# Small attention products over 128 zero-filled rows instead of 64 or 15, in a two-block transformer kernel

**Trace summary.** One profiled execution on the slowest core, in us unless ns is written; L12 is line 12 of the kernel. 1 busy time (PEld: TensorE's weight loads), 2 busy tenths in 40 slices (PEclk: granted clock), 3 DMA queues, 4 the chain that ended last, 5 costly groups with the idle time before them and its releaser, 6 DMA issues.

```text
span 2289.7 us, 26996 instructions
## 1 busy us (share of the span) xinstructions
PE 2248.2 (98%) x10472; PEld 1862.9 (81%) x10472; DVE 1279.9 (56%) x1571; ACT 1046.1 (46%) x1358; POOL 46.7 (2%) x79
## 2 busy tenths in 40 slices
PE   8999999999999999999999999989999999999996
PEld 6877888888888888888888888878888888888885
DVE  6654656545445454444465655577566565665455
ACT  5544564544444344334444556335444444444332
POOL 2000000000000000010000000000000000000000
PEclk9999999999999999999999999999999999999998
DMA  9532537655555555566665444755555555555752
GB/s 307 196 123 93 179 129 275 212 184 191 175 202 189 195 185 185 197 211 205 217 200 168 165 144 151 259 173 192 185 185 168 181 171 181 179 173 181 260 198 87
DMA packets 224900, 426.49 MB, mean 186 GB/s; under 512 B 8139, under 2 KB 43155, under 8 KB 223792
## 3 DMA queue, kind: packets, MB, share of 16 engines
q1 hardware_dynamic: 217312, 396.59, 51.1%
q0 software_dynamic: 7216, 28.41, 3.7%
q10 hardware_dynamic: 288, 0.34, 0.0%
HBM read 415.85 MB, written 8.40 MB: 185 GB/s over the span
## 4 chain that ended last, share of the span: by engine, by line
PE 96%; DVE 2%; ACT 1%; issue 0%; DMA 0%; SPq 0%; ACTq 0%
PE bank L377 30%; PE bank L379 29%; PE bank L378 29%; PE bank L393 1%; PE bank L1989 1%; PE bank L1971 1%; PE bank L1723 1%; DVE wlo L358 0%; ACT whi L352 0%; DVE X L1494 0%; PE bank L2058 0%; PE bank L2057 0%; PE bank L2056 0%; PE bank L1978 0%; PE bank L2037 0%; DVE X L1493 0%
## 5 line engine op out<-in xcount | busy, mean ns | idle before, releaser
L358 DVE TENSOR_TENSOR wlo<-raw,whi 128x1024 fp32r<-128x1024 f32 x752 | 907.3, 1218 | 782.7 <-ACT whi L352 778.8
L352 ACT ACTIVATE whi<-raw 128x1024 fp32r<-128x1024 f32 x752 | 783.0, 1055 | 665.6 <-PE bank L379 656.8
L377 PE MATMUL bank<-whi,T1H 128*128 128x512 f32 (+1 forms) x2144 | 846.2, 395 | 10.5 <-DVE wlo L358 10.5
L379 PE MATMUL bank<-whi,T1L 128*128 128x512 f32 (+1 forms) x2144 | 834.6, 389 | 0.0
L378 PE MATMUL bank<-wlo,T1H 128*128 128x512 f32 (+1 forms) x2144 | 834.2, 389 | 0.0
L377 PEld LDWEIGHTS bank<-whi,T1H 128*128 128x128 f32 x2144 | 404.2, 189 | 93.8 <-issue 10.0
L379 PEld LDWEIGHTS bank<-whi,T1L 128*128 128x128 f32 x2144 | 404.0, 188 | 84.4
L378 PEld LDWEIGHTS bank<-wlo,T1H 128*128 128x128 f32 x2144 | 404.5, 189 | 80.1
L377 PE MATMUL bank<-whi,T2bH 128*128 128x512 f32 x352 | 137.3, 390 | 0.0
L379 PE MATMUL bank<-whi,T2bL 128*128 128x512 f32 x352 | 137.0, 389 | 0.0
L378 PE MATMUL bank<-wlo,T2bH 128*128 128x512 f32 x352 | 136.9, 389 | 0.0
(11 more groups left out here) (367 smaller groups left out, 1561.0 us busy)
## 6 DMA issues: line engine op xcount, KB each, us to landing
raw<-in_ret_w_in SPq DMA_DIRECT2D x64, 1024.0 KB, 4.9
raw<-in_w_ffn_gate SPq DMA_DIRECT2D x44, 1024.0 KB, 5.1
raw<-in_w_ffn_up SPq DMA_DIRECT2D x44, 1024.0 KB, 5.1
raw<-in_w_ffn_down SPq DMA_DIRECT2D x44, 1024.0 KB, 5.1
raw<-in_attn_w_in SPq DMA_DIRECT2D x40, 1024.0 KB, 5.0
raw<-in_w_in SPq DMA_DIRECT2D x39, 1024.0 KB, 4.9
raw<-in_ret_w_in SPq DMA_DIRECT2D x64, 512.0 KB, 4.4
raw<-in_ret_w_out SPq DMA_DIRECT2D x32, 1024.0 KB, 5.0
```

The source lines that it names most:

```text
L352: eng.activation(whi[:, s, :, :n], raw[:, c % RAWS, HALF * hf:HALF * (hf + 1), :n], ACT.Copy).then_inc(hi_ready, 1)
L358: eng.tensor_tensor(wlo[:, s, :, :n], raw[:, c % RAWS, HALF * hf:HALF * (hf + 1), :n], whi[:, s, :, :n].bitcast(F32), ALU.subtract).then_i ...
L377: eng.matmul(o, TH[:, kt, xs], whi[:, s, t, :n], start=first and t == 0, stop=False)
L379: m = eng.matmul(o, TL[:, kt, xs], whi[:, s, t, :n], start=False, stop=last and t == HALF - 1)
```

**Old kernel.**

| | before |
|---|---|
| time, median of 3 | 2291.94 us |
| profiled execution, its own time | 2291.48 us |
| profiled execution, span | 2289.7 us |
| TensorE busy, matmuls | 2248.2 us (98%) |
| TensorE weight loads busy | 1862.9 us (81%) |
| VectorE busy | 1279.9 us (56%) |
| ScalarE busy | 1046.1 us (46%) |
| GpSimd busy | 46.7 us (2%) |
| chain that ended last, share on TensorE | 96% |
| granted TensorE clock, mean | 0.994 |

**Reference program.**

```python
# sparse attention: 15 compressed keys (n), selected and window keys (s), heads of d = 64
s_c = jnp.einsum('btgrd,bngd->bgrtn', q, kc) * scale + rel_bias_heads(dist_c, rel_table)
o_cmp = jnp.einsum('bgrtn,bngd->btgrd', p_c, vc)
s_s = jnp.einsum('bgrtd,bgtkld->bgrtkl', qblk, ksel) * scale + b_s
s_w = jnp.einsum('btgrd,bsgd->bgrts', qblk, kw) * scale + rel_bias_heads(d_w, rel_table)
# stick-breaking attention
z = jnp.einsum('bthd,bshd->bhts', q[:, qs:qe], k[:, :qe]) * scale
log_beta = jax.nn.log_sigmoid(z)
log_1m = jnp.where(mask, log_beta - z, 0.0)
tail = lax.cumsum(log_1m, axis=3, reverse=True) - log_1m
a = jnp.where(mask, jnp.exp(log_beta + tail), 0.0)
```

**Patch.** Queries of one head stand in their own 64 partitions of a 128-partition tile, with zeros in the other 64, so that the product can read all 128 partitions of the keys of two heads. The tiles for the compressed values and their probabilities get 128 partitions, zeros beyond the 15. GpSimd fills the zeros. An eviction of transposed queries becomes two, one for each half of the partitions. Some tiles move to other addresses, and some semaphores are merged.

```diff
-    dqT = at("dqT", MS + 20 * KB, [P, 4, T])
+    dqZ = [at("dqZ0", R0, [P, 4, T]), at("dqZ1", MS + 28 * KB + 512, [P, 4, T])]
-    qT = at("qT", MS + 28 * KB + 512, [P, 4, T])
+    qZ = at("qZ", PJ + 12 * KB, [P, NH, T])
-    PcT = at("PcT", R0 + 22 * KB, [NCMP, 2 * NH, P])
+    PcT = at("PcT", R0 + 22 * KB, [P, 2 * NH, P])
-    VRC = at("VRC", R0 + 5632, [NCMP, NG, HD])
+    VRC = at("VRC", R0 + 5632, [P, NG, HD])
...
+        pool.memset(qZ[:, :, :], 0.0).then_inc(pad_ready, 1)
...
+        pool.memset(PcT[:, :, :], 0.0).then_inc(pad_ready, 1)
+        pool.memset(VRC[:, :, :], 0.0).then_inc(pad_ready, 1)
+        pool.wait_ge(kc_T, 1)
+        for n in range(2):
+            pool.memset(dqZ[n][:, :, :], 0.0).then_inc(pad_ready, 1)
...
             if p == 31:
+                act.wait_ge(pad_ready, 1)
                 for j in range(J):
                     act.wait_ge(qk_T, j + 1)
-                    act.activation(qT[:, :, j * P:(j + 1) * P], bank[6 + j].rearrange("p (r t) -> p r t", r=4), ACT.Copy).then_inc(qkT_out, 1)
+                    for g in range(NG):
+                        gs = slice(HD * g, HD * g + HD)
+                        act.activation(qZ[gs, 4 * g:4 * g + 4, j * P:(j + 1) * P], bank[6 + j][gs, :].rearrange("p (r t) -> p r t", r=4),
+                                       ACT.Copy).then_inc(qkT_out, 1)
...
-                    dst = (dqT, dkT)[n // 2][:, :, (n % 2) * P:(n % 2 + 1) * P]
-                    act.activation(dst, bank[4 + n % 2].rearrange("p (r t) -> p r t", r=4), ACT.Copy,
-                                   scale=HD ** -0.5 if n < 2 else 1.0).then_inc(dT_out, 1)
+                    js, src = slice((n % 2) * P, (n % 2 + 1) * P), bank[4 + n % 2].rearrange("p (r t) -> p r t", r=4)
+                    if n == 0:
+                        act.wait_ge(pad_ready, 5)
+                    if n < 2:
+                        for k in range(2):
+                            hs = slice(HD * k, HD * k + HD)
+                            act.activation(dqZ[k][hs, :, js], src[hs, :, :], ACT.Copy, scale=HD ** -0.5).then_inc(dT_out, 1)
+                    else:
+                        act.activation(dkT[:, :, js], src, ACT.Copy).then_inc(dT_out, 2)
...
-            mm(o[:, 0:P], qT[gs, r, 0:P], kT[gs, kind, P:T], start=True, stop=True)
-            mm(o[:, P:3 * P], qT[gs, r, P:T], kT[gs, kind, :], start=True, stop=True).then_inc(s_full, 1)
+            mm(o[:, 0:P], qZ[:, h, 0:P], kT[:, kind, P:T], start=True, stop=True)
+            mm(o[:, P:3 * P], qZ[:, h, P:T], kT[:, kind, :], start=True, stop=True).then_inc(s_full, 1)
...
-            mm(o[:, 0:T], dkT[hs, k // 2, 0:P], dqT[hs, k // 2, :], start=True, stop=False, skip_group_check=True)
-            mm(o[:, T:T + P], dkT[hs, k // 2, P:T], dqT[hs, k // 2, P:T], start=False, stop=False,
+            mm(o[:, 0:T], dkT[:, k // 2, 0:P], dq[:, k // 2, :], start=True, stop=False, skip_group_check=True)
+            mm(o[:, T:T + P], dkT[:, k // 2, P:T], dq[:, k // 2, P:T], start=False, stop=False,
...
-                        m = mm(o, qT[gs, r, j * P:(j + 1) * P], kcT[gs, 0:NCMP], start=True, stop=True)
+                        m = mm(o, qZ[:, h, j * P:(j + 1) * P], kcT[:, 0:NCMP], start=True, stop=True)
```

More of the change, by code:

```diff
@@ L153, in two_blocks @@
     WT = at("WT", R0 + 18 * KB, [P, NH, P])
-    PcT = at("PcT", R0 + 22 * KB, [NCMP, 2 * NH, P])
+    PcT = at("PcT", R0 + 22 * KB, [P, 2 * NH, P])
     zd = at("zd", R0 + 22 * KB, [P, J, 4, 2, HD])
     z1 = at("z1", PJ + 4 * KB, [P, J, W])
-    z2 = at("z2", MS + 28 * KB + 512, [P, J, W])
+    z2 = at("z2", R0 + 14 * KB, [P, J, W])
     cwB = at("cwB", MS + 8 * KB, [P, 3, W])
@@ L277, in two_blocks @@
     par_out, par_ps, vrow_sb = sem("par_out"), sem("par_ps"), sem("vrow_sb")
-    vscr, bias_in = sem("vscr"), sem("bias_in")
+    bias_in = sem("bias_in")
     zd_ready, msk_in = sem("zd_ready"), sem("msk_in")
@@ L291, in two_blocks @@
     conv_c = sem("conv_chain")
-    cw_in, shift_in, z_conv, ob_ready, gg_in, g_sq, g_ms, g_rs, mixed_ready = (
-        sem(x) for x in ("cw_in", "shift_in", "z_conv", "ob_ready", "gg_in", "g_sq", "g_ms", "g_rs", "mixed_ready"))
+    cw_in, z_conv, ob_ready, gg_in, g_sq, g_ms, g_rs, mixed_ready = (
+        sem(x) for x in ("cw_in", "z_conv", "ob_ready", "gg_in", "g_sq", "g_ms", "g_rs", "mixed_ready"))
+    pad_ready = sem("pad_ready")
     gF_in, xg2, x1_sq, ms2, rs2 = (sem(x) for x in ("gF_in", "xg2", "x1_sq", "ms2", "rs2"))
@@ L307, in two_blocks @@
         sem(x) for x in ("r_rot", "r_T", "r_Tout", "r_S", "r_SM", "r_out", "r_ms", "r_rs", "r_norm", "r_og", "r_TL", "r_vH", "r_prod", "r_SMH"))
-    ln2_in, x4_ready, out_st = sem("ln2_in"), sem("x4_ready"), sem("out_st")
+    x4_ready, out_st = sem("x4_ready"), sem("out_st")
     class Chain:
@@ L557, in _ @@
         pool.wait_ge(vrow_sb, 1)
-        pool.dma_start(scr_bias.rearrange("(h c) -> h c", h=NH), vrow[:, :]).then_inc(vscr, 16)
-        pool.wait_ge(vscr, 16)
+        pool.dma_start(scr_bias.rearrange("(h c) -> h c", h=NH), vrow[:, :]).then_inc(bias_in, 16)
+        pool.wait_ge(bias_in, 16)
         pool.dma_start(bias[:, :, :], bass.AP(scr_bias.tensor, 0, [[1, P], [W, NH], [1, 384]])).then_inc(bias_in, 16)
@@ L573, in _ @@
         pool.wait_ge(z_conv, 3)
[L574 to L577, removed]
+        pool.dma_start(z1[1:P, :, :], Bh[0:P - 1, :, :]).then_inc(cw_in, 16)
+        pool.dma_start(z1[0:1, 1, :], Bh[P - 1:P, 0, :]).then_inc(cw_in, 16)
+        pool.dma_start(z2[2:P, :, :], Bh[0:P - 2, :, :]).then_inc(cw_in, 16)
+        pool.dma_start(z2[0:2, 1, :], Bh[P - 2:P, 0, :]).then_inc(cw_in, 16)
         pool.wait_ge(tb_done, TB["out1"])
@@ L633, in _ @@
         pool.wait_ge(tb_done, TB["ret"] + 2 * RH)
-        pool.dma_start(lnG2[:, :], spread(A["ln_gain_2"][1], D)).then_inc(ln2_in, 16)
-        pool.dma_start(lnB2[:, :], spread(A["ln_bias_2"][1], D)).then_inc(ln2_in, 16)
+        pool.dma_start(lnG2[:, :], spread(A["ln_gain_2"][1], D)).then_inc(ln_in, 16)
+        pool.dma_start(lnB2[:, :], spread(A["ln_bias_2"][1], D)).then_inc(ln_in, 16)
         for b in range(FB):
@@ L680, in out1_block @@
             if dst is Bc:
-                act.wait_ge(vscr, 16)
+                act.wait_ge(bias_in, 16)
             for j in range(J):
@@ L734, in mix_at @@
                 act.activation(kcT[:, 0:NCMP], bank[7][:, 0:NCMP], ACT.Copy).then_inc(kcT_out, 1)
-                act.activation(VRC[:, :, :], bank[7][0:NCMP, P:2 * P].rearrange("p (g d) -> p g d", g=NG), ACT.Copy).then_inc(kcT_out, 1)
+                act.wait_ge(pad_ready, 3)
+                act.activation(VRC[0:NCMP, :, :], bank[7][0:NCMP, P:2 * P].rearrange("p (g d) -> p g d", g=NG), ACT.Copy).then_inc(kcT_out, 1)
                 act.activation(VR[:, :, :, :], bank[5].rearrange("p (k j d) -> p k j d", k=2, j=J), ACT.Copy).then_inc(kcT_out, 1)
@@ L742, in mix_at @@
                     act.wait_ge(pc_T, n + 1)
-                    act.activation(PcT[:, 4 * n:4 * n + 4, :], bank[6 + n % 2][0:NCMP, :].rearrange("p (u t) -> p u t", u=4), ACT.Copy).then_inc(pcT_out, 1)
+                    act.activation(PcT[0:NCMP, 4 * n:4 * n + 4, :], bank[6 + n % 2][0:NCMP, :].rearrange("p (u t) -> p u t", u=4), ACT.Copy).then_inc(pcT_out, 1)
             for n in range(2):
@@ L1161, in mix_at @@
                 dve.wait_ge(cs_full, 1)
-                dve.wait_ge(bias_in, 16)
+                dve.wait_ge(bias_in, 32)
                 for g in range(NG):
@@ L1229, in mix_at @@
             if p == CONV:
-                dve.wait_ge(cw_in, 16)
-                dve.wait_ge(shift_in, 64)
+                dve.wait_ge(cw_in, 16 * 5)
                 tt(yb[:, :, :], z2[:, :, :], rep(cwB[:, 0, :], 0, J), MUL).then_inc(conv_c, 1)
@@ L1488, in ln_end @@
             dve.wait_ge(ln_rs, layer)
-            dve.wait_ge(gain_in, 32)
+            dve.wait_ge(gain_in, 32 * layer)
             for n in range(FB * J):
@@ L1669, in _ @@
         ln_block("out3", X4, xr4, xr4_in, FB - 1, 8)
-        ln_end(X4, 2, ln2_in, lnG2, lnB2, x4_ready, lambda n: None)
+        ln_end(X4, 2, ln_in, lnG2, lnB2, x4_ready, lambda n: None)
     @block.tensor
@@ L1697, in scores @@
             h, kind = u // 2, u % 2
-            gs, r, o = slice(HD * (h // 4), HD * (h // 4 + 1)), h % 4, ubank(u)
+            o = ubank(u)
             if u >= 2:
                 pe.wait_ge(s_max, u - 1)
-            mm(o[:, 0:P], qT[gs, r, 0:P], kT[gs, kind, P:T], start=True, stop=True)
-            mm(o[:, P:3 * P], qT[gs, r, P:T], kT[gs, kind, :], start=True, stop=True).then_inc(s_full, 1)
+            mm(o[:, 0:P], qZ[:, h, 0:P], kT[:, kind, P:T], start=True, stop=True)
+            mm(o[:, P:3 * P], qZ[:, h, P:T], kT[:, kind, :], start=True, stop=True).then_inc(s_full, 1)
         def prob_T(u):
@@ L1729, in stick_z @@
         def stick_z(k):
-            hs, o = slice(HD * (k % 2), HD * (k % 2 + 1)), zbank(k)
+            o, dq = zbank(k), dqZ[k % 2]
             if k == 0:
-                pe.wait_ge(dT_out, 4)
```

(8 more changed lines are left out.)

**After the run.** The kernel now needs 0.52% less time.

The kernel after takes 2279.38 us (median of 4 runs, 2279.17 to 2279.64) against 2291.66 us before (2290.54 to 2292.04, 4 runs): a ratio of 0.9948, 95% interval 0.9936 to 0.9960, or 12.3 us less. The profiled execution has a span of 2277.4 us, 12.3 us less than before.

The account below looks back on a forecast made before the run. The prediction took TensorE to set the pace (busy 98% of the span); gains of 2.4 + 3.0 + 2.4 less 1.1 us for evictions made 6.7 us less, 2285 us, range 2280.5 to 2289.5.

Parts of the forecast that it names:

- Where the gain lies: First projection: the mixers' small products between large weight products cost TensorE their full time, unless another engine paces that stretch.
- The price of the values: 15-row products of the compressed values, two to a head: about 0.15 us each with the way back, 2.4 us gained.
- the scores and stick-breaking units: Small 64-row products on TensorE: ten score units gain 3.0 us, eight stick-breaking units 8 x 0.30 = 2.4 us.
- The reason given: Short products on TensorE: entry, inner step and exit each cost about 0.10 us extra, as if a weight load lay bare.
- Ten of sixteen score units: Scores: the first six run while ScalarE and VectorE pace each other, so ten count, 3.0 us instead of 4.8 us.
- The split evictions: Transposed query banks: doubled evictions lose 1.1 us at the stick-breaking queries, behind ScalarE; the other queries have slack.
- The compressed scores: Products of 15 columns: gain nothing, because they wait for their weights at any height.

**Why the prediction found the place and only half the gain.**

**The main cause of the measured 12.3 us** is that TensorE no longer changes between products of 128 rows and products of 64 or 15 rows. Each change cost 0.15 to 0.20 us: among added products, blocks of twelve took 2.87 us at 128, 64 and 15 rows alike, one change with each, and products of alternating heights 0.417 us each, which makes 0.22 us a product at any height and 0.19 us a change. In the stage that it touches, the kernel loses 80 of them (2 in each of 16 score units, 4 in each of 8 heads' values, 2 in each of 8 stick-breaking units), 12 where another engine sets the pace; the other 68 gave 3.4 + 4.9 + 3.1 = 11.4 us, 0.17 us each. (Two more, around the compressed scores, gave nothing.) The split evictions took 1.5 us back, and stretches of half clock that the trace before has and the trace after has not make 2.6 us. With all the small products short again, and everything else of the change kept, the kernel took 2292.69 us, as long as before (ratio 1.0007, interval 0.9997 to 1.0016) where the change has 0.9948.

**Where the gain lies: right.** The prediction counted scores, values and stick-breaking products, on TensorE's path, and left the rest of the span alone; the two traces differ there.

**The price of the values: the step that failed.** The prediction set "about 0.15 us each, 16 x 0.15 = 2.4 us" for the 15-row products: 0.35 us from the start of a short pair of instructions to the next start, against 0.28 us for a tall pair, and as much again for the way back. The 0.28 us was a quarter of the duration of eight tall instructions (1.10 us), which runs on under the next product; from their start to that of the next product it is 0.92 us, 0.23 us a pair. And each of these short products stands alone between tall ones, so each brings two whole changes, one in and one out, 0.31 us and not 0.15. A head's block shrank from 2.64 to 2.03 us, 8 x 0.61 = 4.9 us, and with the values alone back at 15 rows the kernel took 2284.94 us, 5.6 us more than with the change, of which 4.9 us lie at the values. This term is 2.5 us of the 5.6 us by which the forecast of 6.7 us fell short; the scores and stick-breaking units are 1.1 us of it, and the clock, which the prediction left out, is 2.6 us, while the evictions and the compressed scores take 0.5 us off again.

**The reason given: half right.** The prediction read three gaps of 0.10 us at entry, inner step and exit as a bare weight load of each short product. In blocks of one height there is no such gap, a product takes 0.22 us there. What looked like an inner gap belongs to the change: behind it the first weight load begins with its own matmul and not ahead of it. For a unit whose short products stand together the three gaps sum to nearly the right price (0.30 us predicted, 0.34 us for scores and 0.39 us for stick-breaking units measured); for lone products the reading fails. Putting the two 15-row products of a head next to each other, with just as many of them, took 0.28 us off a head.

**Ten of sixteen score units: the number right.** Six units lie in a stretch that ScalarE and VectorE pace, 23.1 us long before and after. They are the second to the seventh, not the first six, because the first unit still stands ahead of that stretch; TensorE's wait for transposed probabilities grew there from 1.9 to 3.4 us. Scores and stick-breaking units alone put back at 64 rows cost 6.8 us, and 10 x 0.34 + 8 x 0.39 = 6.5 us. The prediction had 5.4 us for the two.

**The clock: put at nothing.** Before, the granted clock was half, 1.2 GHz, for 3.4 us behind the first head's values, and 1.6 us went with it. It stayed at 2.4 GHz there with the change, and also with either kind of product alone put back to short; with both short it fell again at the same place. But with the scores and stick-breaking products alone over 64 rows it fell at 126.1 us instead, and with the 15-row products of each head set next to each other at 125.4 us. Up to 162 us that last kernel runs the same products on TensorE as the kernel with the change, whose trace has no such stretch:

```profile
125.00:130.00 5.00, 5.00 (x16) 3.91 (x16) 3.39 (x10) 2.30 (x3) 0.00 (x0) 0.66 0.00 0
```

```profile
125.00:130.00 5.00, 5.00 (x27) 4.20 (x27) 2.76 (x8) 2.30 (x3) 0.00 (x0) 1.00 0.00 0
```

So the same products can run with such a stretch or without it, and that the change saved these 1.6 us, or the 1.0 us of half clock in the second block, is not shown; as far as these runs tell, it may be luck. A slice of the page does not show 3.4 us; a table by stretches of 5 us does. Why the clock fell at 165 us is open: in the 10 us from 150 us on, ahead of the drop, TensorE was busy for 83% before and for 70% after, so idleness alone does not explain it. Without the 2.6 us the gain would be 9.7 us, about 2282 us by this estimate.

**The split evictions: right in kind, small in size.** 1.1 us were counted for the stick-breaking queries, and the four half-height evictions took 2.44 us where two took 1.09 us, with TensorE waiting 1.68 us for split weights where it waited 0.17 us: 1.5 us. The doubled eviction of the other queries had slack, as said: ahead of the compressed scores the two traces run within 0.1 us of each other.

**The compressed scores: no gain, as said,** and a little less than none. These 32 instructions of 15 columns took 3.48 us, before 3.25 us; from the large product in front of them to the one behind it is 3.72 us, before 3.57 us. Why the two changes that went there brought nothing is open.

So the sum 2.4 + 3.0 + 2.4 - 1.1 = 6.7 us should have been 3.1 + 3.4 + 4.9 - 1.5 - 0.1 = 9.8 us for what the change does to the products and evictions, and 2.6 us of clock on top make 12.4 us, of 12.3 measured.

**What to carry to other kernels.**

Count the changes of contraction height in TensorE's program, not the short products: each change between 128 rows and 64 or 15 cost 0.15 to 0.20 us here, and short products in a row cost what tall ones cost (0.22 us with 128 columns). Fill the short operand with zeros up to 128 rows where it stands alone among tall products, or set the short ones next to each other, which needs no zeros and saved 0.28 us for two changes. Then see what the filling costs the engine that writes the tiles: an eviction over half the partitions took no less than one over all (2.44 us for four, 1.09 us for two), and where that engine also feeds TensorE, part of the gain goes back.

**What the runs showed of the hardware that was not expected.**

TensorE's granted clock fell while the profile has it busy without a pause. In the run with the 96 added products it ran at 2.4 GHz through some 20 us of small products, and halved half way through the mixed pairs: from one start to the next 0.417 us, then 0.72 us (80.40 to 81.12), with TensorE busy all the time.

```profile
80.40 0.80 PE L1913 MATMUL bank<-cst 128*128 128x128 f32 x2
81.12 0.79 PE L1912 MATMUL bank<-cst 15*128 15x128 f32 x2
```

```profile
70.00:80.00 10.00, 10.00 (x58) 7.84 (x58) 0.00 (x0) 0.00 (x0) 0.00 (x0) 0.96 0.01 2
80.00:90.00 10.00, 10.00 (x41) 8.43 (x40) 0.00 (x0) 0.00 (x0) 0.00 (x0) 0.52 0.00 0
```

By 90 us, with the large products back, it was whole again. Changes of height, lasting small products, both or neither can be behind it; the run does not tell them apart.
